# Constant matrix products in six waits of TensorE around the routing, the first expert and the combine stage

### Which function is being tuned?

```python
mixed = jnp.concatenate([a_out, b_out], axis=-1) @ w_out
x = layer_norm(ALPHA * x + gate1 * mixed, ln1_g, ln1_b)
h = x * (1 + scale2) + shift2
# hier_moe(h): group logits, expert logits, top-2, then by expert (ragged)
hid = silu(ragged_dot(xs, w_gate, sizes)) * ragged_dot(xs, w_up, sizes)
ys = ragged_dot(hid, w_down, sizes) * wts[order][:, None]
f = segment_sum(ys, tok_s, num_segments=N)
x = layer_norm(ALPHA * x + gate2 * f, ln2_g, ln2_b)
```

### Which lines change?

A helper multiplies the identity by 512 columns of the constant table into a PSUM bank; the result is read by nobody, and a later product with `start=True` overwrites it. It is called in six waits, with 4, 7, 5, 8, 1 + 4 and 16 products (the 1 ends the routing block and the 4 begin the expert block). Nothing else is changed.

```diff
+        def unused_products(n, out):
+            for _ in range(n):
+                nc.tensor.matmul(out, c("ident"), const[:, 0:512], start=True, stop=True)
...
                             last.then_inc(d_mm, 1)
+                    pe.wait_ge(d_z, NSAMP + 1)
+                    unused_products(4, bank[2 + 2 * (NSAMP % 2)])
                     pe.wait_ge(d_cum, 1)
                     nc.tensor.matmul(bank[7][:, 0:NE], c("ones"), cum[:, DT[TA - 2], :], start=True, stop=True).then_inc(d_cnt, 1)
+                    unused_products(7, bank[2 + 2 * (NSAMP % 2)])
                     turn(TA - 1)
                     logits(TA - 1)
+                    unused_products(5, bank[2 + 2 * (NSAMP % 2)])
...
                     nc.tensor.matmul(bank[7][0:1, 0:NE], c("token", NE)[:, 0:1], isowner[:, :], start=True, stop=True).then_inc(e_ownd, 1)
+                    unused_products(8, bank[0])
                     pe.wait_ge(e_tile, 2)
...
                     last.then_inc(e_list, 1)
+                    unused_products(1, bank[0])
...
+                    unused_products(4, bank[0])
                     turn_rows(0)
...
                     pe.wait_ge(g_diag, 2 * TA)
+                    unused_products(16, bank[7])
                     for t in range(TA):
```

### What did one profiled run look like?

How to read it: one execution, slowest core, us unless ns; L and a number is a source line. 1 busy time by engine, 2 the same in 40 slices (tenths; PEclk the granted TensorE clock), 3 DMA queues, 4 the chain that set the end, 5 groups by cost and what they waited for, 6 DMA issues and landing times. The chain is left out here.

```text
span 1407.4 us, 20393 instructions
## 1 busy us (share of the span) xinstructions
PE 1248.5 (89%) x7425; PEld 586.6 (42%) x7425; DVE 632.8 (45%) x1368; ACT 322.5 (23%) x731; POOL 309.3 (22%) x477
## 2 busy tenths in 40 slices
PE   3989999999999999999944989999999999999654
PEld 1653444444456665445423433434333333433321
DVE  0243988899255553898786101111111111111038
ACT  0343445451167653001100000000000000000024
POOL 0214755556710000423310000000000000000055
PEclk8999999999989999999965999999999999999877
DMA  8816521221212107232119997979999999998664
GB/s 344 314 41 214 199 68 68 68 68 67 77 41 77 37 17 226 87 110 72 49 35 375 340 423 293 369 300 383 412 423 386 422 406 421 390 420 343 268 196 174
DMA packets 94336, 317.48 MB, mean 226 GB/s; under 512 B 19882, under 2 KB 35306, under 8 KB 74780
## 3 DMA queue, kind: packets, MB, share of 16 engines
q1 hardware_dynamic: 76332, 269.90, 49.3%
q10 hardware_dynamic: 12192, 28.59, 5.9%
q0 software_dynamic: 5712, 17.66, 3.8%
HBM read 286.23 MB, written 32.92 MB: 227 GB/s over the span
## 5 line engine op out<-in xcount | busy, mean ns | idle before, releaser
L1960 PE MATMUL psum<-wgu,xgT 128*32 128x256 f32 (+1 forms) x2592 | 339.9, 479 | 23.9 <-DMA wgu<-in_w_up_dram 22.5
L712 PE MATMUL psum<-w_sb,mixT 128*128 128x512 f32 x512 | 227.0, 596 | 0.0
L1960 PEld LDWEIGHTS psum<-wgu,xgT 128*32 128x32 f32 (+1 forms) x2592 | 120.7, 123 | 204.4 <-issue 158.2
L2204 DVE TENSOR_TENSOR hid<-silu,psum 128x256 f32<-128x256 f32 (+1 forms) x57 | 20.8, 366 | 360.8 <-ACT silu L2134 360.8
L1977 PE MATMUL psum<-wd,hidT 128*32 128x256 f32 (+1 forms) x1296 | 166.4, 469 | 0.4 <-ACT hidT L2138 0.4
L712 PEld LDWEIGHTS psum<-w_sb,mixT 128*128 128x128 f32 x512 | 94.7, 190 | 120.6 <-issue 107.9
L2024 POOL DMA_INDIRECT xg<-h_dram,tokens x23 | 23.2, 1007 | 498.8 <-PE psum L1951 456.8
L1524 PE MATMUL psum<-w_o,mixT 128*128 128x512 f32 x256 | 115.7, 607 | 1.1 <-PEq L1197 1.1
L1014 DVE TENSOR_SCALAR_CACHE_REDUCE above<-bias,cand 128x384 int8<-128x384 f32 (+3 forms) x128 | 108.3, 846 | 4.6
L2138 ACT ACTIVATE hidT<-psum 128x256 f32<-128x256 f32 (+1 forms) x57 | 19.3, 339 | 347.4 <-PE psum L1967 347.4
L1977 PEld LDWEIGHTS psum<-wd,hidT 128*32 128x32 f32 (+1 forms) x1296 | 59.2, 121 | 89.8 <-issue 73.5
(11 more groups left out here) (391 smaller groups left out, 1520.0 us busy)
## 6 DMA issues: line engine op xcount, KB each, us to landing
wgu<-in_w_gate_dram SPq DMA_DIRECT2D x64, 1024.0 KB, 13.2
wgu<-in_w_up_dram SPq DMA_DIRECT2D x64, 1024.0 KB, 15.5
wd<-in_w_down_dram SPq DMA_DIRECT2D x64, 1024.0 KB, 12.6
ada_b<-in_w_ada_dram ACTq DMA_DIRECT2D x16, 1024.0 KB, 4.8
ys_dram<-zero SPq DMA_DIRECT2D x18, 512.0 KB, 4.8
ys_dram<-yy ACTq DMA_DIRECT2D x66, 128.0 KB, 6.6
ada_a<-in_w_ada_dram SPq DMA_DIRECT2D x4, 2048.0 KB, 17.2
w_sb<-in_w_in_dram SPq DMA_DIRECT2D x4, 2048.0 KB, 9.3
```

The costliest lines, as they stand in the source:

```text
L712: last = nc.tensor.matmul(bank[2 + n % 2], mixT[:, k, t * P:(t + 1) * P], w_sb[:, k, n0:n0 + 512], start=(k == 0), stop=(k == DC - 1))
L1960: last = nc.tensor.matmul(out[m * j:m * j + m, 0:2 * w], xT[:, k, at:at + m], wgu[:, b, :, k, w * j:w * j + w], start=(k == 0), stop=(k == ...
```

### How long did it take before?

| what | value |
|---|---|
| median of 3 runs | 1403.69 us (1399.91 to 1406.58) |
| the profiled execution's own time | 1409.22 us |
| its span in the profile | 1407.4 us |
| TensorE products (PE), busy | 1248.5 us (89%) |
| VectorE (DVE), busy | 632.8 us (45%) |
| mean granted TensorE clock | 0.943 of full speed |

### What was predicted before the run?

It took the change to pay only where TensorE's clock is raised and TensorE ends the wait. Routing and first expert -4 us, combine +6, sum +2, no change by 0.5%: 1405.5 us, range 1396 to 1413.

### Did it help?

The changed kernel takes 1415.41 us (median of 14 runs, 1410.88 to 1420.9), the kernel before 1405.47 us over its 14 runs. The profiled execution took 1413.38 us, its span is 1411.5 us, against 1407.4 before. The time lies above the range of the prediction.

The account below looks back on a forecast made before the run.

Parts of the forecast that it names:

- routing and first expert: Routing and first expert: net about 4 us earlier, which the expert stage carries on.
- the combine stage: Combine: sixteen products start at 1343.9 at half clock and end near 1360; the first tile ends about 6 us later.
- the five products before the out-projection block's close: Out-projection end: the five products end just past the point where the block closed, about 0.8 us lost.
- a worse case: Strongest way to slower: five and eight products start at half clock, 1.76 us each; routing 9 us later, about 1414 us.
- the eight ahead of the token products: Wait before the routing counts, 6.62 us: eight products start at half clock and end just before the token products.
- the token list: Routing: token products faster at full clock, VectorE's list work ends last; about 2 us gained, partly lost through shared queues.
- transposes and first products at full clock: First expert: at full clock the gate and up instructions gain 2.3 us and the transposes 0.9.

### Why was the prediction wrong?

The change made the kernel 10.7 us slower (ratio 1.0076, 1.0054 to 1.0098), where I forecast 2 us: 4 us gained in routing and first expert, 6 lost in the combine stage. The main cause is the overrun of the sixteen products ahead of the combine stage: with those alone the kernel took 1410.89 us against 1405.2, 5.5 us slower, and with eight in their place 1405.06. This half was forecast. The other half is two things that the forecast sized wrongly or did not have; with all but the sixteen the kernel took 1409.71 us, 4.8 us slower. Of the 9.9 us between the forecast time, 1405.5, and the measured one, 1.8 are neither: the kernel before, at 1403.69 us when I forecast, took 1405.47 over 14 runs.

- **The combine stage: right.** The forecast was that the sixteen begin only with their block, at half clock, end near 16 us after its start, and delay the first tile by 6 us. The trace has 16.1 us for them, and the first tile 6.2 us later from the block's start; the stage ends 5.9 us later. The tile itself took 3.45 us and not 5.91: the clock's gain is real, 2.5 us, but the wait to be filled was 7.4 us (1343.92 to 1351.37 before) and not the 21.8 that stands as TensorE's idle time, most of which lies in the block before.
- **The step that failed: "about 4 us earlier" for routing and first expert.** From the count product after the sample tile's routing to the transposes of the second expert block the changed kernel took 62.8 us against 61.4, 1.4 us more; two other traced kernels with the same products there took 1.7 and 4.0 us more. The forecast had three terms. First, the five products before the out-projection block's close were put at 0.8 us lost, which takes full clock; they lost 3.4, because the clock had dropped just ahead of the last tile's logits (after the seven products TensorE idled 2 us), and they began at 1.2 GHz and took 5.95 us. With the five left out the block closed 0.56 us after VectorE's last operation and not 4.0. I had named this only as the way to a worse case, near 1414 us by five and eight slow products. That the measured time lies there is chance: the eight ahead of the token products also began at half clock, but ended before those, as forecast, and cost nothing. Second, the token list was to give about 2 us, less what the gather loses to the weight loads. It was indeed done 2.5 us sooner after the block's close, but the first gather landed 35.1 us after the close and 35.4 before: it was issued 2.5 us sooner after the close and took 7.5 us in place of 5.3, while the weight loads, which start at the close, filled the DMA until then. Third, 3.2 us were forecast for transposes and first products at full clock; 1.7 came, because the clock fell again near 773 (granted 0.74 from 772 to 774, then 0.50), in the middle of them.
- **The term that was missing: where code lies.** From TensorE's last expert product to the start of the combine block it took 3.7 us longer (18.1 against 14.4 us), with four instruction transfers in place of three. The products put there do nothing in that stretch; they only push the code behind them. With 29 one-column products at the kernel's start and none in the waits, the stretch was 17.6 us with four transfers; with all but the sixteen and 35 more at the start, it was 14.4 with three. This is shown by the traces. In the runs it is not: with the 29 one-column products alone the kernel took 1409.03 us against 1405.58, a ratio of 1.0015 (0.9993 to 1.0037), with 1 in its interval.

An instruction transfer has 16.4 KB (1.03 MB in 63 packets), and the transfers in that stretch come 2.5 to 4 us apart. One call of the helper is four of TensorE's instructions: for 45 calls the changed kernel has 90 products (7515 against 7425) and 90 weight loads more. The Trainium skill, "Advanced Engine Details and Errata", section "ISA Cache", gives a line of 16 KB as 256 instructions. The runs agree: 64 calls make 256 instructions, with 64 ahead the stretch had three transfers as it has with none, and the whole run had 64 transfers in place of 63. One transfer more in the stretch made it about 3.5 us longer here.

Together: 6.2 for the sixteen, 3.7 for the code and 1.4 for routing and first expert are 11.3 us by single traces, against 10.7 (7.6 to 13.8) by the runs. That they come so close is in part luck. The two profiled spans differ by 4.1 us only, because in the changed kernel's trace the count product came 3.2 us earlier and the expert stage was 3.7 us shorter. Both vary over the eight traces, in ranges that overlap with and without the products: the count product starts at 713.0 to 719.2 us, the expert stage lasts 544.9 to 549.5 us. Whether the change moves them stays open.

### What carries over to other kernels?

A product that keeps the clock up has to fit the wait at the clock that it gets, not at the one that it is to bring about: count from the start of its block, price the first ones at half clock, and leave out those behind which an engine waits at a block's close. Idle time in a trace may span two blocks, and only the part in the product's own block can be filled. And instructions added anywhere move all the code behind them: where a program jumps past long pieces that aren't run, compare the instruction transfers and the length of that stretch before crediting a difference to the work.

### What did the runs show of the hardware?

- TensorE's clock fell in the changed kernel between 724 and 726, after the seven products had ended at 721.9 and with only 0.12 us of work from 722 to 724 between. A gap of about the same length before them, 713.3 to 715.4, did not lower it: it stood at 1.00 from 714 to 724. The Trainium skill, "TensorE: Matmul & The Clock Gate", section "What's actually happening", says that the default state is throttled and activity releases it. The two levels in these windows, 0.50 and 1.00, agree.
- The first gather, issued 2.5 us sooner after the block's close, landed hardly earlier while 12 loads of 1 MB, which start at the block's close, held the DMA at about 420 GB/s: 35.1 against 35.4 us after the close. In seven of the eight traces it is 35.1 to 35.5 us, whether the gather was issued 27.6 or 30.1 us after the close, and 36.7 in that of the kernel with nothing but 29 one-column products added at its start.
- A product of one column is not cheap: at the kernel's start, with the granted clock at 1.00, 29 of them took 12.54 us, 0.43 us each, about half of the 0.88 us of one with 512 columns at full clock.
